# A transformer encoder layer in four stages: the meetings of all engines between the stages are taken out

### What is the reference?

```python
h = rms_norm(x, norm_mix)
qa, ka, va, cq, ckv, kr = split(h @ w_in)            # 512, 512, 512, 384, 256, 64
# A: 8 heads of 64, dilated windows (128,1), (512,4), (2048,16), ALiBi bias,
#    the three branches merged by their softmax denominators
o_a = dilated_attention(qa, ka, va, positions)
# B: 4 heads, dense attention over all 4096 keys, low-rank q and kv
qb  = rms_norm(cq, q_norm) @ w_q_up                  # 4 x (128 nope + 64 rope)
kvb = rms_norm(ckv, kv_norm) @ w_kv_up               # 4 x (128 key + 128 value)
o_b = dense_attention([q_nope, rope(q_pe)], [k_nope, rope(kr)], v_b)
x = x + concat(rms_norm(o_a, gout_a), rms_norm(o_b, gout_b)) @ w_out
hq, mk = rms_norm(x, norm_mem_q), rms_norm(mem, norm_mem_kv)    # mem: 256 tokens
x = x + cross_attention(hq @ w_mq, mk @ w_mkv) @ w_mo           # 4 heads of 128
hf = rms_norm(x, norm_ffn)
x = x + (silu(hf @ w_gate) * (hf @ w_up)) @ w_down              # D_FF = 2816
return rms_norm(x, norm_final)
```

### What does the change do?

`phase_end` is gone. Each tile of a later stage that lies where a tile of an earlier stage lay waits on the semaphores of that tile's last users instead, and the areas are dealt out anew so that the first tiles of a stage lie on memory that comes free early; the arena grows from 206 to 207 KB for each partition. Loads of the next stage are issued inside the stage before: q, k and the first v of stage 2 in block 7 of stage 1, latents and up-projection weights of stage 3 in the last head pair of stage 2, and the first mix, x and gain of stage 4 in the second half of stage 3. Stage 1 computes the v tiles ahead of ckv and kr. The last merge of attention A is interleaved with stage 3's up-projections, the memory norm with its dense attention, and the memory keys move from `hp == 0` to `hp == 1`. The casts of the FFN weights are issued after the loads of the memory tokens and their gain, and no longer after the memory keys. The diff, cut to its core:

```diff
+    oast = [view(o_, [128, 1024], BF16) for o_ in (92928, 94976, 120576, 204544)]
...
+    cqnT = view(51968, [128, 3, S], BF16)
+    kpeT = view(76544, [128, S], BF16)
+    ckvnT = view(98048, [128, 2, S], BF16)
+    wq = [view(24576 + i * 3072, [128, 3, 256], BF16) for i in range(2)]
+    wkv = [view(30720 + i * 2048, [128, 2, 512], BF16) for i in range(2)]
+    qpe = [view(34816 + i * 8192, [128, S], BF16) for i in range(2)]
+    qn = [view(122624, [128, S], BF16), view(139008, [128, S], BF16)]
+    kn = [view(130816, [128, S], BF16), view(147200, [128, S], BF16)]
+    vtok = view(188160, [128, 32, 256], BF16)
+    PT5 = [view(155392 + i * 4096, [128, 2, 1024], BF16) for i in range(3)]
...
+    actT = [view(o_ + i * 1024, [128, 512], BF16) for o_, n_ in ((192256, 12), (115456, 3), (204544, 7)) for i in range(n_)]
...
+    TILES = ([("q", i) for i in range(4)] + [("k", i) for i in range(4)] + [("cq", i) for i in range(3)] + [("v", i) for i in range(4)]
+             + [("ckv", i) for i in range(2)] + [("kr", i) for i in range(2)] + [("pe", i) for i in range(4)])
...
-    def phase_end(e, me, k):
-        e.drain().then_inc(END[me], 1)
-        for n, s_ in END.items():
-            if n != me:
-                e.wait_ge(s_, k)
...
             e.dma_start(out=k_d[:, :, blk512(b)], in_=kst[i]).then_inc(sem("kst%d" % i), 16)
+            if b == 7:
+                for n in ("qst", "kst"):
+                    for i_ in range(2):
+                        e.wait_ge(sem("%s%d" % (n, i_)), 64)
+                e.wait_ge(sem("xn"), 32)
+                load_qk(0)
...
             e.dma_start(out=v_d[b * 512:(b + 1) * 512, :].rearrange("(t p) c -> p t c", p=128), in_=vst[i]).then_inc(sem("vst%d" % i), 16)
+            if b == 7:
+                for i_ in range(2):
+                    e.wait_ge(sem("vst%d" % i_), 64)
+                e.wait_ge(sem("pj"), 7 * NTILE)
+                load_v(0, 0)
             e.wait_ge(sem("lat"), 5 * b + 5)
             e.wait_ge(sem("rope"), 3 * b + 3)
             e.dma_start(out=lat_d[:, :, blk512(b)], in_=lst[i]).then_inc(sem("lst%d" % i), 16)
...
         for i in range(2):
-            for n in ("qst", "kst", "vst", "lst"):
-                e.wait_ge(sem("%s%d" % (n, i)), 64)
-        phase_end(e, "sp", 1)
...
-        load_qk(0)
-        for o in range(3):
-            load_v(0, o)
...
+        e.wait_ge(sem("pj"), 8 * NTILE)
+        load_v(0, 1)
+        e.wait_ge(sem("dabs"), len(DISTS))
+        load_v(0, 2)
+        e.wait_ge(sem("rope"), 24)
+        e.wait_ge(sem("lat"), 40)
+        e.wait_ge(sem("lss"), 40)
         load_qk(1)
         for p in range(4):
+            if p == 3:
+                e.wait_ge(sem("S"), 144)
+                for b in range(4):
+                    bs = slice(b * 1024, (b + 1) * 1024)
+                    e.dma_start(out=ckvnT[:, :, bs], in_=lat_d[:, 3:5, bs]).then_inc(sem("lat%d" % b), 16)
...
+        for b in range(4):
+            bs = slice(b * 1024, (b + 1) * 1024)
+            e.dma_start(out=cqnT[:, :, bs], in_=lat_d[:, 0:3, bs]).then_inc(sem("lat%d" % b), 16)
+        e.dma_start(out=kpeT, in_=lat_d[:, 5, :]).then_inc(sem("pel"), 16)
+        e.wait_ge(sem("S"), 176)
+        for p in range(2):
+            e.dma_start(out=qpe[p], in_=lat_d[:, 6 + p, :]).then_inc(sem("pel"), 16)
         for c in range(4):
             store_oa(3, c)
...
         for c in range(4):
             e.wait_ge(sem("oas%d" % c), 64)
-        phase_end(e, "sp", 2)
...
         for mt in range(2):
             e.dma_start(out=xm[mt], in_=mem[mt * 128:(mt + 1) * 128, :]).then_inc(sem("memx"), 16)
         e.dma_start(out=gkvb, in_=bcast_row(g_memkv)).then_inc(sem("gkvb"), 16)
-        for b in range(4):
-            bs = slice(b * 1024, (b + 1) * 1024)
-            e.dma_start(out=cqnT[:, :, bs], in_=lat_d[:, 0:3, bs]).then_inc(sem("lat%d" % b), 16)
-            e.dma_start(out=ckvnT[:, :, bs], in_=lat_d[:, 3:5, bs]).then_inc(sem("lat%d" % b), 16)
-        e.dma_start(out=kpeT, in_=lat_d[:, 5, :]).then_inc(sem("pel"), 16)
-        for p in range(2):
-            e.dma_start(out=qpe[p], in_=lat_d[:, 6 + p, :]).then_inc(sem("pel"), 16)
-        e.wait_ge(sem("mkv"), 6)
-        for q in range(16):
-            if q < 8:
-                if q > 0:
-                    e.wait_ge(sem("wog"), q)
-                e.dma_start(out=wof, in_=w_out[:, q, :]).then_inc(sem("wof"), 16)
-            e.wait_ge(sem("ob"), q + 1)
-            e.dma_start(out=ob_d[:, 2 * (q // 8):2 * (q // 8) + 2, blk512(q % 8)], in_=obst[q % 2]).then_inc(sem("obs%d" % (q % 2)), 16)
-        for i in range(2):
-            e.wait_ge(sem("obs%d" % i), 128)
-        phase_end(e, "sp", 3)
...
-        load_mix(0)
-        load_x(0)
-        for gt, src in ((gmq, g_memq), (gff, g_ffn), (gfi, g_fin)):
+        for q in range(16):
+            if q == 8:
+                e.wait_ge(sem("mkv"), 6)
+            if q == 10:
+                e.wait_ge(sem("obs0"), 80)
+                load_mix(0)
+                load_x2(0)
+                e.dma_start(out=gmq, in_=bcast_row(g_memq)).then_inc(sem("gmq"), 16)
+            if q >= 8:
+                if q > 8:
+                    e.wait_ge(sem("wog"), q - 8)
+                e.dma_start(out=wof, in_=w_out[:, q - 8, :]).then_inc(sem("wof"), 16)
+            e.wait_ge(sem("ob"), q + 1)
+            e.dma_start(out=ob_d[:, 2 * (q // 8):2 * (q // 8) + 2, blk512(q % 8)], in_=obst[q % 2]).then_inc(sem("obs%d" % (q % 2)), 16)
+        e.wait_ge(sem("PV5"), 256)
+        e.wait_ge(sem("wbf"), 48)
+        load_x2(1)
+        e.dma_start(out=wd, in_=wd_bf).then_inc(sem("wd"), 16)
+        for gt, src in ((gff, g_ffn), (gfi, g_fin)):
             e.dma_start(out=gt, in_=bcast_row(src)).then_inc(sem("gains"), 16)
-        e.wait_ge(sem("wbf"), 48)
-        e.dma_start(out=wd, in_=wd_bf).then_inc(sem("wd"), 16)
-        load_x(1)
+        for i in range(2):
+            e.wait_ge(sem("obs%d" % i), 128)
         load_mix(1)
...
-        phase_end(e, "pool", 1)
...
-        phase_end(e, "pool", 2)
+        e.wait_ge(sem("S"), 176)
         for hp in range(2):
             e.dma_start(out=wq[hp], in_=w_qup[:, :, hp * 512:hp * 512 + 256]).then_inc(sem("wup"), 16)
             e.dma_start(out=wkv[hp], in_=w_kvup[:, :, hp * 512:(hp + 1) * 512]).then_inc(sem("wup"), 16)
+        e.wait_ge(sem("S"), 192)
         e.dma_start(out=wmkv, in_=w_mkv).then_inc(sem("wmkv"), 16)
+        e.wait_ge(sem("gkvb"), 16)
+        for dst, src in ((wg_bf, w_gate), (wu_bf, w_up)):
+            e.dma_start(out=dst.rearrange("p j c f -> (p j) (c f)"), in_=src.rearrange("p j c f -> (p j) (c f)")).then_inc(sem("wbf"), 16)
+        e.dma_start(out=wd_bf.rearrange("p j f -> (p j) f"), in_=w_down.rearrange("p j f -> (p j) f")).then_inc(sem("wbf"), 16)
         e.wait_ge(sem("mkv"), 6)
         e.dma_start(out=wmq, in_=w_mq).then_inc(sem("wm"), 16)
         e.dma_start(out=wmo, in_=w_mo).then_inc(sem("wm"), 16)
-        for dst, src in ((wg_bf, w_gate), (wu_bf, w_up)):
-            e.dma_start(out=dst.rearrange("p j c f -> (p j) (c f)"), in_=src.rearrange("p j c f -> (p j) (c f)")).then_inc(sem("wbf"), 16)
-        e.dma_start(out=wd_bf.rearrange("p j f -> (p j) f"), in_=w_down.rearrange("p j f -> (p j) f")).then_inc(sem("wbf"), 16)
...
+            elif k == 2:
+                e.wait_ge(sem("ev"), 96)
...
-            if hp == 0:
+            if hp == 1:
                 memory_keys()
...
-        phase_end(e, "pe", 3)
...
+            if n == 0 and c == 0:
+                e.wait_ge(sem("P5"), len(SLOTS))
+                e.wait_ge(sem("nc5"), 16)
...
-                if k in (11, 13):
-                    latent_rstd(b, (k - 11) // 2)
+                if k in (11, 18):
+                    latent_rstd(b, 0 if k == 11 else 1)
...
-        phase_end(e, "act", 1)
...
-                    if p > 0 and i >= 6 and (i - 6) % 10 == 0 and i <= 36:
-                        log_of_sums(p - 1, (i - 6) // 10)
-                    if p > 0 and i >= 8 and (i - 8) % 10 == 0 and i <= 38:
-                        reciprocals_a(p - 1, (i - 8) // 10)
-        for c in range(4):
-            log_of_sums(3, c)
-            reciprocals_a(3, c)
-        phase_end(e, "act", 2)
+                    if p > 0 and i in (2, 8, 14, 20):
+                        log_of_sums(p - 1, (i - 2) // 6)
+                    if p > 0 and i in (4, 10, 16, 22):
+                        reciprocals_a(p - 1, (i - 4) // 6)
...
         for hp in range(2):
             for qb in range(8):
                 k = 48 * hp + 2 * qb
                 out_of_bank(k, qn[0][:, blk512(qb)], ps[RAWB[k % 4]])
+                if hp == 0 and qb % 4 == 1:
+                    log_of_sums(3, qb // 4)
+                if hp == 0 and qb % 4 == 3:
+                    reciprocals_a(3, qb // 4)
             for qb in range(8):
                 k = 48 * hp + 16 + 4 * qb
                 out_of_bank(k, qn[1][:, blk512(qb)], ps[RAWB[k % 4]])
```

(186 more changed lines are left out.)

37 lines of the change are left out of this document (11 added, 26 removed).

### What does the profiler show before the change?

The page is one execution under the profiler, slowest core; times in us unless marked ns, Lnnn a source line. Parts: engine busy times, 40 slices in busy tenths (PEclk is TensorE's granted clock), DMA queues, the critical chain, the costliest instruction groups (busy, mean ns, idle before and its releaser), DMA issues.

```text
span 2804.4 us, 41771 instructions; the slowest of 8 cores (2779.2 to 2804.4 us)
## 1 busy us (share of the span) xinstructions
PE 2503.0 (89%) x14338; PEld 1101.8 (39%) x14600; DVE 1578.4 (56%) x1774; ACT 1363.9 (49%) x1787; POOL 257.4 (9%) x390
## 2 busy tenths in 40 slices
PE   5999969992899998999956999999999999998998
PEld 2444424440433333333313444444444444444443
DVE  5766535552699997999954434434353443434442
ACT  3455447772588886888844332333323233332321
POOL 1000011100000200000000111201011120201120
PEclk9999989996999999999977999999999999999999
DMA  9855364426599200000034323323152332314141
GB/s 198 199 134 132 84 142 90 98 32 155 113 109 116 55 19 9 5 8 5 8 89 137 110 72 116 125 98 108 36 173 68 131 110 98 115 37 157 61 143 61
DMA packets 148026, 263.36 MB, mean 94 GB/s; under 512 B 60128, under 2 KB 101088, under 8 KB 145248
## 3 DMA queue, kind: packets, MB, share of 16 engines
q0 software_dynamic: 37552, 120.09, 18.4%
q1 hardware_dynamic: 110272, 140.59, 18.3%
HBM read 240.18 MB, written 65.54 MB: 109 GB/s over the span
## 4 chain that ended last, share of the span: by engine, by line
PE 75%; DMA 7%; DVE 6%; issue 5%; ACT 5%; SPq 2%; DVEq 0%; ACTq 0%; POOL 0%; POOLq 0%
PE psum L907 11%; PE psum L884 9%; PE psum L892 9%; PE psum L704 7%; PE psum L582 6%; PE psum L679 6%; PE psum L684 4%; PE psum L796 4%; DMA arena<-x 3%; PE psum L603 3%; DVE arena L1399 2%; PE psum L624 2%; PE psum L858 2%; PE psum L814 2%; PE psum L608 2%
## 5 line engine op out<-in xcount | busy, mean ns | idle before, releaser
L1399 DVE TENSOR_TENSOR arena<-arena 128x2048 f32<-128x2048 f32 x240 | 555.9, 2316 | 46.4 <-ACT arena L1078 24.2
L1078 ACT ACTIVATE arena<-psum 128x1024 bf16<-128x1024 f32 x512 | 496.5, 1022 | 119.0 <-PE psum L684 112.3
L1169 ACT ACTIVATE arena<-psum 128x512 f32<-128x512 f32 x176 | 105.0, 596 | 487.9 <-PE psum L884 487.8
L884 PE MATMUL psum<-arena 128*128 128x512 bf16 x1382 | 330.4, 380 | 7.0 <-DMA arena<-wu_bf 4.0
L892 PE MATMUL psum<-arena 128*128 128x512 bf16 x1363 | 329.6, 381 | 2.4
L907 PE MATMUL psum<-arena 128*128 128x512 bf16 x1365 | 312.1, 379 | 13.0 <-DVE arena L1463 11.2
L1492 DVE SCALAR_TENSOR_TENSOR arena<-arena,psum 128x512 f32<-128x512 f32 x176 | 120.9, 687 | 290.4 <-ACT arena L1169 289.4
L679 PE MATMUL psum<-arena 128*128 128x512 bf16 x993 | 262.5, 379 | 14.9 <-ACT arena L1078 10.4
L704 PE MATMUL psum<-arena 128*128 128x512 bf16 x993 | 261.0, 381 | 14.5 <-ACT arena L1042 10.1
L533 POOL DMA_DIRECT2D arena<-wg_bf x176 | 94.8, 539 | 1493.0 <-PE psum L892 1098.8
L582 PE MATMUL psum<-arena 128*128 128x512 bf16 x936 | 218.4, 386 | 10.9 <-DVE arena L1279 3.9
(11 more groups left out here) (146 smaller groups left out, 2800.8 us busy)
## 6 DMA issues: line engine op xcount, KB each, us to landing
arena<-wg_bf POOLq DMA_DIRECT2D x176, 256.0 KB, 3.1
arena<-wu_bf POOLq DMA_DIRECT2D x176, 256.0 KB, 3.2
arena<-x SPq DMA_DIRECT2D x64, 512.0 KB, 8.5
out<-arena SPq DMA_DIRECT2D x32, 512.0 KB, 5.6
lat_d<-arena SPq DMA_DIRECT2D x8, 1024.0 KB, 9.1
wg_bf<-w_gate POOLq DMA_DIRECT2D x1, 5632.0 KB, 72.0
wu_bf<-w_up POOLq DMA_DIRECT2D x1, 5632.0 KB, 124.6
wd_bf<-w_down POOLq DMA_DIRECT2D x1, 5632.0 KB, 173.8
```

The costliest lines, as they stand in the source:

```text
L884: ins = e.matmul(out=ps[j % 2], lhsT=wgu[J % 3][:, 0, c, :], rhs=hgF[:, c, :], start=(c == 0), stop=(c == 7))
L1078: e.activation(out=PT5[G % 3][:, kt % 2, :], in_=psum[:, SLOT_OF[q, kt] % 3 * 1024:SLOT_OF[q, kt] % 3 * 1024 + 1024], func=AF.Exp, scale=S ...
L1399: e.tensor_tensor(out=accD, in0=accD, in1=PT5[G % 3].rearrange("p a b -> p (a b)"), op=ALU.add).then_inc(sem("ad"), 1)
```

### What were the times without the change?

| | before |
|---|---|
| median of 3 runs | 2825.19 us (2819.98 to 3104.07) |
| the profiled execution, its time | 2805.98 us |
| its span on the slowest core | 2804.4 us |
| TensorE busy | 2503.0 us (89%) |
| VectorE busy | 1578.4 us (56%) |
| ScalarE busy | 1363.9 us (49%) |
| GpSimd busy | 257.4 us (9%) |
| HBM traffic | 240.18 MB read, 65.54 MB written |

### Faster or slower?

Run time went down by 2.8%.

| | before | after |
|---|---|---|
| median of 10 runs each | 2832.6 us | 2752.41 us |
| ratio | | 0.9724, 95% interval 0.9706 to 0.9743 |
| the profiled execution, its time | 2805.98 us | 2751.76 us |
| its span on the slowest core | 2804.4 us | 2750.4 us |
| spans of the eight cores | 2779.2 to 2804.4 us | 2743.4 to 2750.4 us |

The change saves 2.76%, or 78 us of 2832.6. Single runs of both kernels reach 3075 us and more, with one half of the chip at a lower clock; the ratio is taken without them.

What follows compares the result with a forecast made beforehand. TensorE was taken to bound the kernel inside stages, only latency at the three meetings. Savings of 110 us, less about 3, 2 and 2 coming back, net 103, taking 2825 to 2722 us; range 2692 to 2762.

Steps and rivals of the forecast that it cites:

- the second meeting: Between stages 2 and 3: of a 69 us window, 6.5 us counted as real work, so 62 us saved.
- the last merge of attention A: Moved into the up-projections of stage 3, where ScalarE is busy 12.19 of 21 us: costs about 3 us.
- The first meeting: Between stages 1 and 2: of a 22 us window, 1.5 us is real work and 1 left for v; saves 19.
- the new tile order: In stage 1: packs VectorE's rotations and latents at the end of each block, costing about 2 us.
- The third meeting: Between stages 3 and 4: 37 us less 3 of work, with denominators and last reciprocals still ahead of ScalarE's squares; saves 29.
- The memory norm inside attention B: In stage 3: the norm moves onto VectorE inside dense attention, costing about 2 us.

### Why was the prediction right, and where its sum was off?

The forecast was 2722 us, 103 saved; measured are 2752.4 us and 78 saved. The direction and the mechanism were right: TensorE stood still at the meetings for loads that were issued late. Three sizes were off, and one term was missing.

- **The main cause of the gain is the second meeting, and it was sized right.** Forecast were 62 us less 3, since the last merge of attention A now shares VectorE and ScalarE with the up-projections, 59 in all; measured are 56 (the stretch between the attentions shrank by 66.9 us, 11 of them memory keys that only moved). With this meeting put back in full (merge ahead, loads behind, casts held until the latents have landed) the kernel took 2805 instead of 2752 us, and the stretch from attention A to attention B 87 instead of 30.5 us. With the meeting and the merge put back but the loads left ahead it was 46.4 us. So of 56 us the loads ahead carry 40, and the meeting with the merge ahead of it 16. In that last run TensorE stood still for 18.7 us on core 4, and only the last 2.5 of them, with a store in them, came after the end of the merge.
- **The first meeting was sized at 19 us, less 2 for the new tile order; it gave 8.** Two steps failed. The new order of the tiles costs more than 2 us: TensorE waits about 1 us in each of six blocks for the rotation of kr on VectorE, and the last projection starts at 355 us instead of 349; with the old order put back it started at 347. And the end of stage 1 isn't free of waits: VectorE is late with the last mask on the distances that the first scores of attention A need. The timeline of the changed kernel, core 0 (start us, us, engine, line):

```profile
356.64 3.63 POOL L519 COPY arena<-arena 128x4096 bf16<-128x4096 bf16 x1 [348.16 <-PE psum L590]
356.73 3.65 DVE L1241 TENSOR_TENSOR arena<-arena 128x192 bf16<-128x192 bf16 x1
360.23 3.62 POOL L524 COPY arena<-arena 128x4096 bf16<-128x4096 bf16 x1
...
360.74 0.48 PE L622 MATMUL psum<-arena 128*128 128x384 bf16 x2 [4.26 <-DVE arena L1241]
361.69 2.70 DVE L1287 TENSOR_TENSOR arena<-arena 128x512 bf16<-128x512 f32 x1
```

  A mask takes VectorE 0.28 us in the median; this one (the second row) took 3.65, just as long as GpSimd's copy of k beside it (the first row), and TensorE waited 4.26 us for it. Before, the copy began only behind the meeting, with VectorE at rest. With the old tile order put back the masks were done ahead of the copy, the wait was 0.2 us, and attention A ended 9 us sooner, though v came later. The Trainium skill, page "SBUF — State Buffer", section "SBUF: two separate sides", says that GpSimd and a VectorE operation with two SBUF inputs take one pair of ports by an exclusive lock and the loser blocks for the whole instruction; the trace agrees (0.28 to 3.65 us for the mask, and 0.69 to 2.70 for the sum of the rotation beside the second copy).
- **The third meeting was sized at 29 us; it gave 15 on the median core.** The step that failed is the choice of the core: the 37 us window was read on core 4, the slowest of before. There the stretch from attention B to the output projection fell from 33.7 to 8.1 us, near the forecast, but the median core had only 23.5 us to lose.
- **The memory norm inside attention B was put at 2 us; that attention grew by about 3** (13.7 us longer, with 11 for the memory keys, which only moved). No run takes the norm out alone.
- **Not in the sum at all: stage 4.** It was taken as unchanged. In the profiles its median rose from 1249 to 1275 us, and TensorE's waits for the residual add, which waits for x (the input of the layer, loaded again), from 41 to 64. The change brings the two cores of a pair (0-1, 2-3, 4-5, 6-7) within 5 us of one another, and then they slow each other's x loads and stores. With the odd cores held back by 16 us ahead of stage 4, pairs 13 us or more apart had waits of 35 to 43 us and a stage 4 of 1244 to 1248 us. But this took little from the timed gain, because a second profile of the kernel before, at 2831 us, also had a pair 1.8 us apart, with 1272 to 1275 us in stage 4, and that pair set its time. The first profile, at 2806 us, had none, which is why profile against profile shows 54 us and the timed runs 78. The timed gain is thus about the gain ahead of stage 4 (75 us on the median core).
- **What was luck.** The forecast read its waits in an execution of 2806 us, without such a pair, and took them off 2825 us, the median of timed runs. Of 14 timed executions of the kernel before, 13 took 2810 to 2832 us and in each the slowest core ended within 4.3 us of the other of its pair, so most seem to have such a pair; that is inferred from their spans, not seen in traces. Had the kernel before as a rule run as in the first profile, the change would have saved 54 us, about half of the 103 forecast. That the missing term hardly shows in the timed gain is luck.

### What carries over to other kernels?

A meeting of engines costs little by itself: here 2.5 us with the last store, and 16 of 56 us with the merge that had to be done ahead of it; 40 were the loads that could start only behind it. Bring the loads ahead first, and see what bulk transfers they then run beside: 17 MB of weights cast in DRAM next to the same loads made the stretch between the two attentions 158 us longer (245 against 87 us). Cores that share something can lose in one stage by being in step: here some 25 us of stage 4 may still be had on every core, since a delay of 16 us on the odd core that set one pair 13.6 us apart brought stage 4 of both its cores from 1273 to 1275 us down to 1244 to 1247. When engines that were kept apart may overlap, look for pairs that block one another, such as a GpSimd copy beside the small VectorE operation that TensorE waits for. And take a stretch of a program for eight cores from the median core and from two executions, since the slowest core of one execution shows its waits at their longest.

### What did the runs show of the hardware that was not expected?

- Two cores of a pair that go through stage 4 in step, where each loads 2 MB of x and stores 2 MB of output per block, slow each other: the median x load of 512 KB took 10.2 us on cores 6 and 7 of the kernel before (1.8 us apart) and 7.6 to 7.8 on the six others of the same execution; TensorE's waits were 61 to 67 instead of 38 to 42 us. The Trainium skill, page "HBM Reference", section "Specifications (TRN2)", says that the two cores of an HBM domain share its bandwidth; the traces agree in that it is cores 0-1, 2-3, 4-5 and 6-7 that disturb each other, and not cores of different pairs (cores 0, 3 and 4 of the same execution came within 2.0 us of one another and kept a stage 4 of 1247 to 1250 us). Which shared part it is, the memory or the way to it, no run here tells apart.
- The kernel with three meetings scatters its cores by 27 us at the start of stage 4, the one without by 10 us. The kernel with more scatter had the shorter stage 4 (1249 against 1275 us).
- Loads issued by SyncE starve beside bulk casts issued by GpSimd: latents of 512 KB each landed 162.2 us after their issue with 17 MB of casts in flight, and after 29.5 us when the casts were held until they had landed.
